# Two blocks of a network on one core: tile 1's residual and norm reordered around routing and dot products, query pieces moved, zero products added in gaps

## The diff under test

Around the first block's expert layer, tile 1's residual is done in two halves, one ahead of the routing of pair 0 and one within it; its norm comes whole before the first dot product (before, it came behind the first one), and ScalarE and TensorE follow that order. Tile 1's query product moves ahead of the row products, and head 1's query comes in eight pieces of two products instead of four of four. The routing of pairs 1 to 3 sits at other rows, and the queries of heads 2 to 7 start ten rows later (row 18 of 32 instead of row 8). The load of the second block's first weight slab waits for all gathers but the last two; the next slab waits for those. In the second block the sums for tile 1's last norm come ahead of tile 0's route product, and the norm's variance ahead of reading that product. Zero products are put at six places: two and two around the last turn of the first attention, eight and four around tile 1's sum of squares and query, four before the second block's first product, three before the last sum of squares; five at a later place become four. Three functions that nothing calls are removed (not shown).

```diff
     pl += [(f"wa{i}", "D", ["w_pa"] if i == 3 else []) for i in range(4)]
     pl += [(f"wb{i}", "D", ["w_pb"] if i == 3 else []) for i in range(4)]
     pl += [("xq0", "D", []), ("xq1", "D", []), ("ss4a", "D", []), ("xr0", "D", ["w_o_20"]), ("xr1", "D", ["w_o_21"])]
-    pl += [("rt0", "D", []), ("ss4b", "D", []), ("hu0", "A", []), ("hu1", "A", []), ("rt1", "D", []), ("hu2", "A", []), ("hu3", "A", [])]
+    pl += [("ss4b", "D", []), ("rt0", "D", []), ("hu0", "A", []), ("hu1", "A", []), ("rt1", "D", []), ("hu2", "A", []), ("hu3", "A", [])]
     pl += [("pos", "D", []), ("cnt", "D", [])]
     return pl
...
     ROUTE = 18
     FIRST_ROUTE = 24
+    QUERY_ROW = 18
+
     block = ctx.enter_context(nc.Block())
...
                 sp.dma_start(crow[:, :], g["c_row_2"].partition_broadcast(P)).then_inc(c_in, 16)
             if name == "in2_0":
                 for k in range(NROW):
+                    sp.wait_ge(row_in[k], 16 * (NPAIR * TOPK // NROW - (1 if k >= NROW - 2 else 0)))
+            if name == "in2_1":
+                for k in range(NROW - 2, NROW):
                     sp.wait_ge(row_in[k], 16 * NPAIR * TOPK // NROW)
             if name in late[4:6]:
                 sp.wait_ge(chunk_ready, INDEX["acc3"] + 1)
...
             fill(HEADS - 1)
             weighted(1)
             fill(HEADS)
+            if nth == 0:
+                keep_running(f"{tag}AT1", 2)
             turn_heads(1)
             fill(HEADS + 1)
+            if nth == 0:
+                keep_running("ya0", 2)
             wait_emptied(pe, f"{tag}AT1")
         pe.wait_ge(consts_in, 32)
...
         done(out_features(bank("xb1"), 1, 7, 8))
         turn_tokens(0)
         turn_tokens(1)
+
+        def open_sums(i, name):
+
+            wait_emptied(pe, name)
+            nc.tensor.matmul(ps[i][:, :], zero, cst[:, 0:512], start=True, stop=False)
+
+        pe.wait_ge(zero_ready, 1)
+        open_sums(0, "ht0")
+        open_sums(1, "ht1")
+        keep_running("ss2b", 8)
         sum_tile(1)
+        open_sums(2, "xb0")
+        open_sums(3, "xb1")
+        keep_running("pqc", 4)
         def second_tile_query():
...
                     last = nc.tensor.matmul(b[:, p * P:(p + 1) * P], w0[:, k, p * P:(p + 1) * P], hT[:, k, P:T], start=(k == 0), stop=(k == DC - 1))
             done(last)
-        pe.wait_ge(zero_ready, 1)
-        for i, name in enumerate(("ht0", "ht1", "xb0", "xb1")):
-            wait_emptied(pe, name)
-            nc.tensor.matmul(ps[i][:, :], zero, cst[:, 0:512], start=True, stop=False)
+        second_tile_query()
         def expert_row(t, k, n, last_of_tile=False):
...
                 expert_row(m % 2, r % NROW, n + 1, last_of_tile=m >= NPAIR - 2 and r == TOPK - 1)
                 if m == NPAIR - 1 and r == 4:
                     sum_tile(0, 2)
-                h, j = m // 2 + 2, n % (2 * TOPK) - TOPK // 2
                 if n == 0:
-                    second_tile_query()
-                if n == 1:
                     wait_emptied(pe, "pqc")
                     first_scores("scc", 1)
                     turn_tokens(2)
-                if n == 2:
+                if n == 1:
                     turn_tokens(3)
-                if 2 <= n < 6:
-                    query(1, 4 * n - 8, 4 * n - 4)
-                if n == 6:
+                if 1 <= n < 9:
+                    query(1, 2 * n - 2, 2 * n)
+                if n == 10:
                     key_scores(1)
-                if h < PH and 0 <= j < 2 * DC:
+                h, j = divmod(n - QUERY_ROW, 2 * TOPK)
+                h += 2
+                if n >= QUERY_ROW and h < PH and j < 2 * DC:
                     query(h, j, j + 1)
-                elif h < PH and j == 2 * DC + 3:
+                elif n >= QUERY_ROW and h < PH and j == 2 * DC + 3:
                     key_scores(h)
         def token_tile(name, slab_name, t, fresh=None, between=None):
...
                 last = nc.tensor.matmul(b[:, :], hT[:, k, t * P:(t + 1) * P], w[:, k, :], start=(k == 0), stop=(k == DC - 1))
             done(last)
+        keep_running("zq0", 4)
         token_tile("zq0", "in2_0", 0, fresh=2, between=lambda: sum_tile(1, 2))
         token_tile("zk0", "in2_1", 0)
         token_tile("zv0", "in2_2", 0)
...
             t, half = divmod(i, 2)
             turn4(f"hu{i}", lambda q: hT[:, 4 * half + q, tile(t)])
+        keep_running("ss4b", 3)
+        sum_tile(1, 3)
         route_tile(0)
-        sum_tile(1, 3)
         turn_routed(0)
         turn_routed(1)
-        keep_running("rt1", 5)
+        keep_running("rt1", 4)
         route_tile(1)
         turn_routed(2)
         turn_routed(3)
...
         freed(A(stage, take("sca")[:, 0:2 * NKEY], ACT.Copy))
         for i in range(2):
             freed(A(htok[:, i // 2, (i % 2) * 512:(i % 2 + 1) * 512], take(f"ht{i}")[:, :], ACT.Copy))
+        squares_tile(1)
         soft(0)
-        squares_tile(1)
+        root(NORMS["n2b"], P)
+        modulated(1, 1)
         for m in range(NPAIR):
             act.wait_ge(gate_ready, m + 1)
             for r in range(TOPK):
                 n = m * TOPK + r
                 k, col = r % NROW, n % 32
-                j, h = n % (2 * TOPK) - TOPK // 2, m // 2 + 2
                 if n == 1:
-                    root(NORMS["n2b"], P)
-                    modulated(1, 1)
+                    freed(A(qT[:, 0, :].rearrange("p (a t) -> p a t", a=2)[:, :, P:T], take("pqc")[:, 0:T].rearrange("p (a t) -> p a t", a=2), ACT.Copy))
                 if n == 2:
-                    freed(A(qT[:, 0, :].rearrange("p (a t) -> p a t", a=2)[:, :, P:T], take("pqc")[:, 0:T].rearrange("p (a t) -> p a t", a=2), ACT.Copy))
-                if n == 3:
                     freed(A(sc[:, 0, T:2 * T], take("scc")[:, 0:2 * NKEY], ACT.Copy))
                     freed(A(htok[:, 1, 0:512], take("ht2")[:, :], ACT.Copy))
-                if n == 4:
+                if n == 3:
                     freed(A(htok[:, 1, 512:1024], take("ht3")[:, :], ACT.Copy))
-                if n == 7:
+                if n == 9:
+                    soft(1)
+                if n == 10:
                     query_out(1)
-                if n == 8:
-                    soft(1)
-                if n == 9:
+                if n == 13:
                     scores_out(1)
-                if h < PH and j == 2 * DC + 2:
+                if n == TOPK + 2:
+                    soft(2)
+                h, j = divmod(n - QUERY_ROW, 2 * TOPK)
+                h += 2
+                if n >= QUERY_ROW and h < PH and j == 2 * DC + 2:
                     query_out(h)
-                if h < PH and j == 2 * DC + 6:
+                if n >= QUERY_ROW and h < PH and j == 2 * DC + 6:
                     scores_out(h)
                 if m == NPAIR - 1 and r == 3:
                     squares_tile(0, 2)
...
                 if n >= NROW:
                     act.wait_ge(row_free[k], n // NROW)
                 A(diag[:, k, :], ident, ACT.Copy, scale=wexp[:, col:col + 1]).then_inc(diag_ready, 1)
-            if m + 2 < NPAIR:
+            if 0 < m < NPAIR - 2:
                 soft(m + 2)
...
         residual_tile(0, 1)
         norm_tile(0)
         slab_dots("bda3", 2, 4)
+        residual_tile(1, 0)
         def route(m, part):
             n = [0 if part == 0 else 7]
...
             if m == 0:
                 top8_of(best, bpos, cand, 0)
                 decode(0, 8)
+                residual_tile(1, 1)
                 then(V.match_replace(out=cand, in_to_replace=best[:, 0:8], in_values=cand, imm_value=-BIG), plain=True)
                 top8_of(best, bpos, cand, 8)
                 weigh()
...
         route(0, 0)
         route(0, 1)
         gates(0)
-        residual_tile(1, 0)
-        residual_tile(1, 1)
+        norm_tile(1)
         for m in range(NPAIR):
             for r in range(TOPK):
-                if m == 0 and r == 1:
-                    norm_tile(1)
-                if m == 0 and r == 4:
+                if m == 0 and r == 3:
                     wait_emptied(dve, "scc")
                     route(1, 0)
-                if m == 0 and r == 6:
+                if m == 0 and r == 5:
                     route(1, 1)
-                if m == 1 and r == 8:
+                if m == 0 and r == 14:
+                    wait_emptied(dve, "sc1")
+                    route(2, 0)
+                if m == 1 and r == 0:
+                    route(2, 1)
+                if m == 1 and r == 4:
                     mod_bias(1, 0)
                     amuls(2, "g_norm1_2")
-                if r == (10 if m == 0 else 4) and m + 2 < NPAIR:
+                if 0 < m < NPAIR - 2 and r == (8 if m == 1 else 4 if m % 2 else 10):
                     if m % 2 == 0:
                         wait_emptied(dve, f"sc{(m + 2) // 2}")
                     route(m + 2, 0)
-                if r == (13 if m == 0 else 12) and m + 2 < NPAIR:
+                if 0 < m < NPAIR - 2 and r == (12 if m % 2 else 14):
                     route(m + 2, 1)
```

(3 more changed lines are left out.)

## The computation

```python
h2 = rms_norm(x, norm2_g[l]) * (1 + scale2) + shift2
x = x + gate2 * peer_ffn(h2, w_query[l], sub_keys[l], expert_u[l], expert_v[l])
...
def block(xt):                                   # peer_ffn, a tile of 128 tokens
    q = (xt @ w_query).reshape(TOKEN_BLOCK, PEER_HEADS, 2, PEER_HALF)
    s = jnp.einsum('thpd,hpnd->thpn', q, sub_keys, preferred_element_type=jnp.float32)
    s_top, i_top = lax.top_k(s, K)               # K = 16
    cand = (s_top[:, :, 0, :, None] + s_top[:, :, 1, None, :]).reshape(TOKEN_BLOCK, PEER_HEADS, K * K)
    cand_idx = (i_top[:, :, 0, :, None] * N_KEYS + i_top[:, :, 1, None, :]).reshape(TOKEN_BLOCK, PEER_HEADS, K * K)
    best, pos = lax.top_k(cand, K)
    idx = jnp.take_along_axis(cand_idx, pos, axis=-1)
    g = jax.nn.softmax(best, axis=-1)
    u = expert_u[idx]
    v = expert_v[idx]
    act = jax.nn.gelu(jnp.einsum('td,thkd->thk', xt, u))
    return jnp.einsum('thk,thkd->td', (g * act).astype(xt.dtype), v)
...
h2 = modulate(rms_norm_2(x, g_norm2[l]), sh2, sc2)          # second block
x = x + ga2[:, None, :] * hierarchical_moe(h2, w_rg[l], b_rg[l], w_re[l], b_re[l], w1[l], w3[l], w2[l])
```

## Baseline

| | |
|---|---|
| median of 3 runs | 1654.13 us (1653.8 to 1659.03) |
| the profiled execution's own time | 1657.17 us |
| its span | 1655.1 us |
| TensorE busy | 88% |
| VectorE busy | 53% |
| ScalarE busy | 29% |
| GpSimd busy | 17% |
| mean DMA rate | 360 GB/s |
| chain that ended last, by engine | TensorE 55%, DMA 30%, VectorE 11%, issue 2%, ScalarE 1% |

### One profiled run, no edit

How to read it: one execution, slowest core, us unless ns; L and a number is a source line. 1 busy time by engine, 2 the same in 40 slices (tenths; PEclk the granted TensorE clock), 3 DMA queues, 4 the chain that set the end, 5 groups by cost and what they waited for, 6 DMA issues and landing times.

```text
span 1655.1 us, 25299 instructions
## 1 busy us (share of the span) xinstructions
PE 1462.5 (88%) x9902; PEld 1180.6 (71%) x9902; DVE 882.8 (53%) x2303; ACT 482.4 (29%) x1289; POOL 285.6 (17%) x260
## 2 busy tenths in 40 slices
PE   4999998888888888989789899999999998888887
PEld 3888878788888888879778847888855444444444
DVE  5687766787777777777775636521442111111112
ACT  2052212544444444444444412210311111111111
POOL 0000000335344534444445200000000000000000
PEclk9999999899999998999999999999999999999999
DMA  9554785999999999999999978466578999999997
GB/s 390 232 204 153 304 329 218 374 393 421 421 420 417 421 420 419 411 420 421 421 418 416 380 319 318 187 264 248 201 308 368 431 430 430 431 432 431 431 430 318
DMA packets 57115, 595.80 MB, mean 360 GB/s; under 512 B 6464, under 2 KB 6848, under 8 KB 8000
## 3 DMA queue, kind: packets, MB, share of 16 engines
q1 hardware_dynamic: 20160, 326.12, 47.5%
q0 software_dynamic: 36864, 268.45, 39.3%
HBM read 593.50 MB, written 1.05 MB: 359 GB/s over the span
## 4 chain that ended last, share of the span: by engine, by line
PE 55%; DMA 30%; DVE 11%; issue 2%; ACT 1%; POOL 0%; SPq 0%; DVEq 0%; POOLq 0%
PE bank L651 16%; DMA weight_slabs<-in_w_moe 15%; PE bank L913 14%; DMA gathered_rows<-in_expert_uv,work 11%; PE bank L1074 5%; PE bank L818 3%; PE bank L958 3%; PE bank L1047 2%; DMA weight_slabs<-in_slabs 2%; PE bank L1102 1%; DVE gathered_rows L1863 1%; PE bank L847 1%; DVE weight_slabs L1863 1%; DVE weight_slabs L1464 1%; DMA weight_slabs<-in_expert_uv,work 1%
## 5 line engine op out<-in xcount | busy, mean ns | idle before, releaser
L913 PE MATMUL bank<-work,weight_slabs 128*128 128x128 f32 x2048 | 273.8, 297 | 67.2 <-ACT work L1315 67.1
L913 PEld LDWEIGHTS bank<-work,weight_slabs 128*128 128x128 f32 x2048 | 268.0, 212 | 76.8 <-ACT work L1315 74.0
L913 PE MATMUL bank<-work,gathered_rows 128*128 128x128 f32 x2048 | 247.9, 278 | 13.6 <-ACT work L1315 13.5
L913 PEld LDWEIGHTS bank<-work,gathered_rows 128*128 128x128 f32 x2048 | 240.4, 193 | 24.7 <-ACT work L1315 21.9
L1863 DVE CUSTOM_DVE_ANT_0 gathered_rows<-gathered_rows,work 128x1024 f32<-128x1024 f32 x128 | 156.2, 1225 | 131.5 <-DMA gathered_rows<-in_expert_uv,work 130.4
L1398 POOL DMA_INDIRECT gathered_rows<-in_expert_uv,work x128 | 140.7, 1099 | 425.9 <-DVE work L1834 288.0
L651 PE MATMUL bank<-hT,weight_slabs 128*128 128x256 f32 x960 | 212.9, 382 | 1.1 <-ACT hT L1156 1.1
L651 PEld LDWEIGHTS bank<-hT,weight_slabs 128*128 128x128 f32 x960 | 182.9, 191 | 30.2 <-issue 5.4
L1398 POOL DMA_INDIRECT weight_slabs<-in_expert_uv,work x128 | 144.7, 1131 | 220.3 <-PE bank L913 215.3
L1863 DVE CUSTOM_DVE_ANT_0 weight_slabs<-weight_slabs,work 128x1024 f32<-128x1024 f32 x128 | 151.3, 1221 | 35.7 <-DMA weight_slabs<-in_expert_uv,work 32.5
L2060 DVE COPY work<-bank 128x512 f32<-128x512 f32 x32 | 22.1, 691 | 257.3 <-PE bank L1035 257.3
(11 more groups left out here) (345 smaller groups left out, 1632.9 us busy)
## 6 DMA issues: line engine op xcount, KB each, us to landing
weight_slabs<-in_w_moe SPq DMA_DIRECT2D x29, 4096.0 KB, 25.3
weight_slabs<-in_slabs SPq DMA_DIRECT2D x55, 2048.0 KB, 11.7
weight_slabs<-in_w_moe SPq DMA_DIRECT2D x35, 2048.0 KB, 25.4
gathered_rows<-in_w_moe SPq DMA_DIRECT2D x2, 2048.0 KB, 15.0
weight_slabs<-in_slabs SPq DMA_DIRECT2D x2, 1024.0 KB, 14.6
gathered_rows<-in_expert_uv,work POOLq DMA_INDIRECT x128
weight_slabs<-in_expert_uv,work POOLq DMA_INDIRECT x128
weight_slabs<-in_slabs SPq DMA_DIRECT2D x1, 1664.0 KB, 28.6
```

What stands on the lines that cost most here:

```text
L913: ins = nc.tensor.matmul(ps[2 * t + c // 4][:, (c % 4) * P:(c % 4 + 1) * P], row_at[k][:, D + c * P:D + (c + 1) * P], diag[:, k, :], start ...
```

## Timing with the edit

Run time stayed within half a per cent, up by 0.24%.

The changed kernel takes 1659.28 us against 1654.9 us, medians of 22 runs each: a ratio of 1.0024 with a 95% interval of 1.0016 to 1.0032. It is slower by some 4 us, a little above the range that was given (1645.5 to 1658 us). The two profiled executions differ as much: spans of 1659.1 and 1655.1 us. So the two traces can be set side by side, stage by stage. The starts and durations are those of the chain of waits and of the timelines; the sum of the last column is the difference of the spans. Each column is one execution, and the first two rows scatter between traces of the same work, as the table of the experiments shows.

A forecast was written before the change was run, and what follows sets the result against it. The prediction took the gathers, with DMA engines at 418 GB/s, to bound the expert layer, where the change mostly acts; 2 + 1 us won and 1.5 lost made about 1.5 us won: 1652.5 us, range 1645.5 to 1658 us.

The forecast's parts named there:

- The way to the other side: Norm ahead of the dots prolongs the first shortage, zero products delay what follows: about 1660 us; slower by over 0.3%: 0.14.
- first shortage: Expert layer: buffers come free late as VectorE alternates routing with dot products; claimed to stay, so no gain.
- At the last norm ... about 1.5 us lost: Last norm: three zero products ahead of the sum, tile 0's route product behind it; about 1.5 us lost.
- The second shortage: Expert layer, routing of pair 2 within the first sixteen rows; moved behind row 13, should mostly go: about 2 us won.
- the first refill comes some 2 us later: Expert layer: with the whole norm ahead of the first dot product, the first refill comes some 2 us later.
- the following ones come no sooner: Expert layer: refills after the first one were claimed to come no sooner than before, so the first shortage stays.
- The earlier load of the second block's first slab: Second block's first weight slab, loaded earlier: should win about 1 us more.
- The zero products after the first attention: Two ahead of the product after the first attention delay it about 1 us; a higher clock may give that back.

## Review

### Why the prediction was wrong

The prediction summed 2 us won in the first block's expert layer, 1 us won by an earlier load of the second block's first weight slab and 1.5 us lost at the second block's last norm, and forecast 1652.5 us. Measured were 1659.28 us against 1654.9 us, ratio 1.0024 (1.0016 to 1.0032). The loss at the last norm was read rightly; of the 3 us of gains none reached the end, and two losses, one of 1.4 us and one of 1.1 us, were not in the sum. The way to the other side that had been named, a longer first shortage and zero products that delay what follows, at about 1660 us, is near what happened. That its time agrees is partly luck, since the slab that came 1.4 us late is in none of its terms.

**The main cause of the measured outcome is the part at the second block's last norm: 1.67 of the 4.0 us between the two profiles are lost there, the largest single loss.** There TensorE is the limit and never waits. Seven zero products of 0.86 us stand there instead of five, and the stretch from the last projection product to the end of tile 1's route product takes 12.14 us instead of 10.47 us. The clock then came back later for the first expert product, another 1.07 us, whose link with the norm is likely and not proved. With this part put alone into the old kernel the trace showed the same two lengths and the time rose by 2.0 us (interval 0.0 to 4.0). With this part alone taken out of the new kernel both lengths were as before, and the time was 2.3 us under that of the changed kernel, with an interval too wide to tell by itself. Two more zero products in the old order alone made the stretch 12.19 us and the kernel 3.0 us slower (1.0 to 5.0). The late slab, told below, is the next loss, 1.4 us.

Point by point:

- *"At the last norm ... about 1.5 us lost": right.* It measured 1.67 us. The words named two mechanisms, the zero products and the route product of tile 0 moved behind the sum. Each is enough alone: with the new order and only five zero products the stretch was still 11.88 us, since VectorE waits 1.42 us for that route product between the variance and the reciprocal.

- *The second shortage "should mostly go ... about 2 us won": this is the step that failed.* A shortage is a stretch of the expert layer in which the DMA engines move less than the 418 GB/s that they hold over most of it, because buffers come free late. The second, at 350 to 360 us, did go, but the first grew, and the sum hardly shrank: from 300 to 400 us the engines moved 396 GB/s before and 397 GB/s after, which is 5.3 us and 5.0 us short of 418 GB/s. The prediction had said that "the first shortage stays". It did not stay: one row fewer is dotted ahead of the second part of pair 1's routing, so after five refills of buffers, the last at 316.23 us, none follows until 322.98 us, and the DMA engines fell to 247 GB/s from 320 to 330 us. The clock stood at 0.83 in that window, and each refill that followed waited for a row and a piece of the query. The estimate that the first refill comes some 2 us later was near: measured from the first gather it came 1.46 us later. That the following ones come no sooner was wrong: the next four came 1.3 to 2.4 us sooner, and the gap opened behind them. Moreover VectorE then waited 7.32 us for head 1's scores, which come later now, before it could route pair 2, as the changed kernel's timeline shows:

```profile
337.33 0.29 DVE L1799 COPY work<-work 128x256 f32<-128x256 f32 x1 [7.32 <-ACT work L1275]
```

  Over the whole of the gathers, kernels that started them between 285.4 and 287.0 us took 653.4 to 653.9 us in the old order (four) and 655.2 to 656.7 us in the new one (three). The two of the old order that started later, the profile before among them, took 655.7 us. So against an equal start the new order loses 1.3 us or more, not only the 1.04 us between the two profiles.

- *The earlier load of the second block's first slab "should win about 1 us": the load did, and four zero products that the sum had at nothing took it back.* The slab was issued 5.3 us earlier (941.32 instead of 946.58 us) and took 9.6 us instead of 7.4 us to land, for it shared the DMA engines with the last row set, whose dot product came 4.32 us after the one before it (at 943.61 us) instead of 2.44 us. VectorE's timeline of the changed kernel:

```profile
947.93 1.23 DVE L1860 CUSTOM_DVE_ANT_0 weight_slabs<-weight_slabs,work 128x1024 f32<-128x1024 f32 x1 [3.08 <-DMA weight_slabs<-in_expert_uv,work]
```

  Still it landed 7.3 us after the last dot product but one instead of 9.9 us. The chain of waits, before and after:

```profile
954.05 5.40 PE bank L958 x8
```

```profile
952.27 3.44 PE bank L647 x8
955.70 3.43 PE bank L967 x8
```

  Counted from that dot product, TensorE was through with the last rows and the slab was there after 8.66 us (952.27 us), where before the block's first product began after 9.97 us (954.05 us): 1.3 us won. But 3.44 us of zero products stood ahead of it now. The product then ran at the full clock and took 3.43 us for its first four pieces instead of 5.40 us, which paid back only 1.97 us: from the last dot product but one to there it is 15.52 us instead of 15.37 us. In three of the old-order kernels the clock was as high there without zero products, and the same stretch took 13.7 to 13.8 us. No run took these four zero products out alone.

- *The zero products after the first attention "delay it by about 1 us; a higher clock behind them may give that back": they did both, and a gain beyond that is not shown.* The product behind them started 1.0 us later and took 13.98 us instead of 16.51 us, so it ended 1.5 us sooner than in the profile before. But in four of the five other traces without these zero products it took 14.08 to 15.77 us and ended between 242.80 and 244.29 us, as with them (244.18 us); the profile before is a slow case. With them alone the ratio was 0.9991 (0.9981 to 1.0002).

- *Not foreseen: a slab that lands 1.4 us later, far from any edited line.* The slab that VectorE waits for ahead of the second attention shared its load with an instruction fetch of 0.02 MB in all four kernels that have at least twelve more zero products in TensorE's queue ahead of it, and VectorE waited 4.5 to 4.6 us; in the five others it waited 2.0 to 3.1 us. Twelve zero products put between late rows of the old kernel, with no other change, brought the fetch and the wait of 4.58 us, and a time 2.3 us longer (0.2 to 4.3). From the end of the block's first four products to its first attention scores the four took 74.9 to 75.0 us and the five others 73.4 to 73.5 us. The Trainium skill, "Runtime: NRT & Kernel Launch", section "Instruction fetch mechanics", says that a queue of instructions is refilled in blocks of 16 KiB and that crossing a block is mostly hidden. The trace agrees with the size, one packet of 0.02 MB. Its cost was not hidden here, since it fell into a transfer that VectorE was waiting for.

- *Not settled: the later return of the clock before the expert blocks.* TensorE's clock in windows of 5 us (PEclk is the third number from the right), before:

```profile
1195.00:1200.00 5.00, 3.62 (x18) 1.98 (x18) 2.31 (x15) 0.77 (x3) 0.00 (x0) 0.67 0.96 378
1200.00:1205.00 5.00, 3.50 (x20) 2.23 (x20) 2.45 (x10) 0.38 (x1) 0.00 (x0) 0.50 0.05 20
1205.00:1210.00 5.00, 5.00 (x37) 1.41 (x30) 0.17 (x1) 1.01 (x2) 0.00 (x0) 0.81 0.13 36
```

  and after:

```profile
1195.00:1200.00 5.00, 2.20 (x16) 1.97 (x15) 3.26 (x23) 2.78 (x5) 0.00 (x0) 0.77 0.57 179
1200.00:1205.00 5.00, 3.92 (x18) 2.08 (x18) 2.54 (x13) 0.00 (x0) 0.00 (x0) 0.50 0.60 241
1205.00:1210.00 5.00, 4.38 (x22) 1.94 (x25) 1.10 (x5) 0.38 (x1) 0.00 (x0) 0.50 0.01 3
1210.00:1215.00 5.00, 5.00 (x32) 1.62 (x25) 0.69 (x1) 1.88 (x2) 0.00 (x0) 0.86 0.37 105
```

  At 1.2 GHz TensorE stood for 10.2 us before (3.3 + 5.0 + 1.9) and for 13.7 us after (2.3 + 5.0 + 5.0 + 1.4). All four kernels with a longer stretch at the last norm had 17.5 to 18.0 us from there to the end of the first expert product; of the five without it four had 16.4 to 16.7 us, but one had 17.97 us. So the link with the last norm is likely and not proved.

### What to carry to other kernels

Zero products that keep TensorE's clock up are free only where TensorE waits: where the chain of waits joined its pieces without a gap, each cost its whole 0.86 us here. A change that takes such a wait away, as the earlier slab did, takes the room of the zero products with it. When buffers bound a stage, count how many are freed ahead of each long piece of work of the engine that frees them; moving such pieces apart deepened one shortage here by nearly as much as it removed of others. And look at stages that were not edited, for a longer queue of instructions moved a fetch here into a transfer that VectorE waits for. Last, a single profile before can be a slow case: two stages that looked like a gain or a small loss against it read otherwise against the traces of other kernels with the same work there.

### What was not expected of the hardware

- A single instruction fetch of 0.02 MB beside two slab loads of 2 MB each goes with the slab landing after 13.4 to 13.5 us (four kernels) instead of 11.8 to 12.0 us (five) from its issue.
- In five kernels with the same work up to the first gather (the old one and four variants of it that were edited behind that point) the first gather was issued anywhere between 285.49 and 290.02 us. Two traces are better compared by the length of a stage than by when it ends.
